# Attention scores and sums in two matmul passes instead of three, by stacked halves of k and paired halves of v

## The chip, the cores and the metric

The kernel runs on one core of one Trainium2 chip. The metric is the device time of one launch in microseconds (us), the median of three runs. A profiled execution is a run of its own, with its own time. TensorE, VectorE (DVE in rows), ScalarE (ACT), GpSimd (POOL) and SyncE (SP) each take their instructions in program order; between engines the kernel waits on semaphores.

## What is computed

A decoder trunk of two layers on 512 tokens of width 1024, in float32. The change lies in the attention of the second layer, 16 heads of 64 columns. Cut to what matters:

```
def stick_breaking_mixer(h, w_qkv, w_o):
    q, k, v = jnp.split(h @ w_qkv, 3, axis=-1)          # 16 heads of 64
    return stick_breaking_attention(q, k, v) @ w_o
...
# for query t, key s < t:
z = q.k / sqrt(64)
log_keep = where(s < t, -softplus(z), 0)
suffix = sum of log_keep over the keys between s and t
a = where(s < t, exp(log_sigmoid(z) + suffix), 0)
o = a @ v
```

All other stages (four gated feed-forward blocks, one convolution mixer, norms) are as before.

## The kernel before

Every float32 product is made from two rounded parts, x = x_hi + x_lo, where x_hi is the value rounded by a copy and x_lo is the rest from a subtraction. A product then takes three passes on TensorE: hi by hi, hi by lo, lo by hi (the helper `three`, L398 to L402). q and k of two neighbouring heads come out of one projection: 128 partitions, of which the even head has 0 to 63 and the odd head 64 to 127. Projection n is q of pair n // 2 where n is even, and k where it is odd.

Keys lie on partitions, queries on columns. For a head, only the queries from a key block on are computed: 512, 384, 256 and 128 columns for the four blocks of 128 keys, 1280 in all (`SCORES`).

Each engine has a loop over h from 0 to 17, written out by hand as a software pipeline:

- TensorE (L963): `scores(h)`, `suffix(h - 1)`, `attend(h - 2)`, `project(h + 3)`. From h = 13 on, pieces of the output projection (`out_part`) take the place of the projections. `scores` uses 64 rows of the array, since a head has 64 columns of q and k; all others use 128. `attend` takes the v of the pair as weights (128 columns) and so makes a sum for both heads of the pair, of which half the partitions belong to head h.
- ScalarE (L1459): absolute value, exponential and logarithm of head h into `keep`; the exponential `prob` of head h - 1, once `suffix` is done; `split_proj(h + 2)`, which rounds q or k; a copy of head h - 2's 64 partitions into `o_att`; in odd heads from 3 on, `split_out`, which rounds the pair's o over the spent columns of v; in odd heads also `split_static`, the rounding of a weight chunk (128x2048).
- VectorE (L2041): `scale_proj(h + 2)` takes the projection out of PSUM; in even heads `split_static`, the lower part of the weight chunk; `keep` of head h (maximum and sum); `proj_low(h + 2)`; `keep_hi` and `keep_lo`; `prob_hi` and `prob_lo` of head h - 1; in odd heads `split_out`.
- GpSimd (L2239): four masks on the diagonal blocks of `keep` of head h, then four on `prob` of head h - 1.

`keep`, `prob` and their parts have one buffer each, so the absolute value of head h waits for `keep_lo` of head h - 1.

## Time and profile before

| | us |
|---|---|
| median of three runs | 1890.79 |
| lowest and highest | 1887.05, 1893.06 |
| the profiled execution's own time | 1877.12 |
| its span, first to last instruction | 1875.4 |

The profiled execution was shorter than the three timed runs. Times in rows are microseconds from the start of its span. A row of a timeline gives start, duration, engine, line of the kernel and instruction; in square brackets stand the idle time of that engine just before, and what ended it. "128*128" is the part of the array that a matmul uses (rows by columns). PEld is the loading of weights, PE the matmul.

### The profile page before, as it was taken

The page shows a single profiled execution, that of the slowest core. Times are in us where ns is not written, and L with a number is a line of the kernel's source. Part 1 is how long each engine was busy: PE and PEld are TensorE (multiplying, and loading weights), DVE is VectorE, ACT ScalarE, POOL GpSimd, SP SyncE. Part 2 cuts the span into 40 slices and gives each one's busy share as a digit, 9 for nine tenths or more (in the row PEclk, how much of TensorE's full clock was granted, in tenths as well). Part 3 has the DMA queues.
Part 4 walks back from the last instruction along what each step waited for, and adds up shares of the span by engine and source line. Part 5 has one row for each costly group of instructions (what it writes and reads, how often), then busy time and mean ns, then how long its engine had stood idle before and what let it go on. Part 6 is the DMA issues. An engine that isn't in the chain of part 4 may idle for free.

```text
span 1875.4 us, 29435 instructions
## 1 busy us (share of the span) xinstructions
PE 1841.6 (98%) x11817; PEld 1647.8 (88%) x11817; DVE 1426.8 (76%) x1309; ACT 912.5 (49%) x1110; POOL 503.8 (27%) x379
## 2 busy tenths in 40 slices
PE   6999999999999999999999999999999999999998
PEld 6999988887789999888999998888888889999886
DVE  7898876589888879755889885654777688899753
ACT  6444543355275445444554453434655475455442
POOL 3344402200023443001344410221333223443021
PEclk8999999999999999999999999999999999999999
DMA  8788642232277786436778742222111277886321
GB/s 226 181 196 192 159 138 90 74 95 68 79 154 183 182 200 157 135 90 146 181 175 194 187 139 91 89 90 68 46 45 45 68 159 173 202 192 173 114 90 45
DMA packets 228251, 248.84 MB, mean 133 GB/s; under 512 B 7781, under 2 KB 196273, under 8 KB 227649
## 3 DMA queue, kind: packets, MB, share of 16 engines
q1 hardware_dynamic: 179232, 195.58, 34.0%
q0 software_dynamic: 48816, 51.98, 18.0%
q8 instruction: 62, 1.02, 0.2%
q14 instruction: 29, 0.23, 0.0%
q10 hardware_dynamic: 112, 0.03, 0.0%
HBM read 241.27 MB, written 2.10 MB: 130 GB/s over the span
## 4 chain that ended last, share of the span: by engine, by line
PE 78%; DVE 10%; ACT 4%; issue 3%; POOL 2%; DMA 2%; DVEq 0%; ACTq 0%; POOLq 0%
PE ps L604 34%; PE ps L400 13%; PE ps L401 13%; PE ps L402 13%; DVE w_lo L1541 3%; DVE y L1834 2%; DMA stage<-in_w_ffn_gate_dram 2%; PE ps L934 2%; POOL chain L2164 1%; PE ps L913 1%; PE ps L919 1%; ACT w_hi L1074 1%; DVE w_lo L1512 1%; PE ps L566 1%; ACT w_hi L1036 1%
## 5 line engine op out<-in xcount | busy, mean ns | idle before, releaser
L1541 DVE TENSOR_TENSOR w_lo<-stage,w_hi 128x1024 fp32r<-128x1024 f32 x264 | 435.5, 1662 | 19.4 <-ACT w_hi L1074 17.9
L604 PE MATMUL ps<-xs_hi,w_hi 128*128 128x256 f32 x2464 | 340.7, 280 | 10.7 <-ACT w_hi L1074 9.1
L604 PE MATMUL ps<-xs_lo,w_hi 128*128 128x256 f32 x2464 | 338.6, 279 | 2.6 <-DVE xs_lo L1752 1.9
L604 PE MATMUL ps<-xs_hi,w_lo 128*128 128x256 f32 x2464 | 338.7, 279 | 0.5 <-DVE w_lo L1541 0.2
L604 PEld LDWEIGHTS ps<-xs_hi,w_hi 128*128 128x128 f32 x2464 | 309.2, 189 | 13.5 <-issue 12.9
L604 PEld LDWEIGHTS ps<-xs_lo,w_hi 128*128 128x128 f32 x2464 | 308.8, 189 | 3.6 <-DVE xs_lo L1752 2.5
L604 PEld LDWEIGHTS ps<-xs_hi,w_lo 128*128 128x128 f32 x2464 | 308.6, 189 | 1.6 <-DVE w_lo L1541 1.5
L400 PE MATMUL ps<-xs_hi,w_hi 128*128 128x512 f32 x704 | 278.7, 396 | 0.7 <-issue 0.4
L401 PE MATMUL ps<-xs_lo,w_hi 128*128 128x512 f32 x704 | 278.2, 395 | 0.0
L402 PE MATMUL ps<-xs_hi,w_lo 128*128 128x512 f32 x704 | 278.2, 395 | 0.0
L1074 ACT ACTIVATE w_hi<-stage 128x1024 fp32r<-128x1024 f32 x176 | 181.3, 1055 | 161.5 <-DMA stage<-in_w_ffn_gate_dram 113.3
L1674 DVE TENSOR_TENSOR xs_lo<-hid,xs_hi 128x1024 fp32r<-128x1024 f32 x88 | 110.6, 1257 | 176.0 <-ACT xs_hi L1192 176.0
L1192 ACT ACTIVATE xs_hi<-hid 128x1024 fp32r<-128x1024 f32 x88 | 93.3, 1060 | 259.7 <-PE ps L402 254.8
L1074 ACT ACTIVATE w_hi<-chain 128x1024 fp32r<-128x1024 f32 x132 | 139.4, 1056 | 143.9 <-POOL chain L2164 128.8
L1541 DVE TENSOR_TENSOR w_lo<-chain,w_hi 128x1024 fp32r<-128x1024 f32 x132 | 160.6, 1218 | 54.5 <-ACT w_hi L1074 54.2
L2164 POOL TENSOR_TENSOR chain<-chain,stage 128x1024 f32<-128x1024 f32 x44 | 125.4, 2851 | 205.0 <-DVE w_lo L1541 205.0
L400 PEld LDWEIGHTS ps<-xs_hi,w_hi 128*128 128x128 f32 x704 | 132.2, 188 | 34.4 <-issue 2.2
L402 PEld LDWEIGHTS ps<-xs_hi,w_lo 128*128 128x128 f32 x704 | 132.2, 188 | 32.0
L401 PEld LDWEIGHTS ps<-xs_lo,w_hi 128*128 128x128 f32 x704 | 132.2, 188 | 31.4
L2158 POOL TENSOR_TENSOR chain<-chain,stage 128x1024 f32<-128x1024 f32 x40 | 109.0, 2724 | 183.1 <-DMA stage<-in_w_ffn_gate_dram 138.3
L2133 POOL TENSOR_TENSOR sq<-x_res 128x512 f32<-128x512 f32 x23 | 34.2, 1489 | 337.4 <-DVE x_res L1527 336.0
L2145 POOL DMA_DIRECT2D chain<-in_w_ffn_gate_dram x43 | 57.6, 1339 | 214.0 <-DMA chain<-in_w_ffn_up_dram 214.0
(240 smaller groups left out, 2705.0 us busy)
## 6 DMA issues: line engine op xcount, KB each, us to landing
stage<-in_w_ffn_up_dram SPq DMA_DIRECT2D x88, 512.0 KB, 4.1
stage<-in_w_ffn_gate_dram SPq DMA_DIRECT2D x88, 512.0 KB, 5.9
stage<-in_w_ffn_down_dram SPq DMA_DIRECT2D x88, 512.0 KB, 3.8
chain<-in_w_ffn_gate_dram POOLq DMA_DIRECT2D x47, 512.0 KB, 7.6
stage<-in_w_ffn_gate_dram POOLq DMA_DIRECT2D x44, 512.0 KB, 8.5
chain<-in_w_ffn_up_dram SPq DMA_DIRECT2D x43, 512.0 KB, 7.2
stage<-in_w_qkv_dram SPq DMA_DIRECT2D x24, 512.0 KB, 4.7
stage<-in_w_in_ab_dram SPq DMA_DIRECT2D x16, 512.0 KB, 4.6
```

Source lines behind the costliest of these rows:

```text
L400: pe.matmul(to, a_hi, b_hi, start=start, stop=False, skip_group_check=True)
L401: pe.matmul(to, a_hi, b_lo, start=False, stop=False, skip_group_check=True)
L402: return pe.matmul(to, a_lo, b_hi, start=False, stop=stop, skip_group_check=True)
L604: mm = pe.matmul(ps[:, bank + BANK_OF[item], t * HS:(t + 1) * HS], w[:, slot, (2 * k + t) * P:(2 * k + t + 1) * P], xs[:, PART_OF[item], k ...
L934: mm = pe.matmul(ps[:, 7, b * P:S], v[:, b, j * P:(j + 1) * P], part[:, KEY_OFF[b]:KEY_OFF[b] + KEY_COLS[b]], start=(n == 0 and b == 0), s ...
L1074: act.activation(w_hi[:, slot, :], raw(step, item), ACT.Copy).then_inc(item_hi_made, 1)
L1192: act.activation(xs_hi[:, PART_S2 + e % 2].rearrange("p k c -> p (k c)"), hid[:, 2 * pair:2 * pair + 2, :].rearrange("p a s -> p (a s)"), ...
L1541: dve.tensor_tensor(w_lo[:, slot, :], src, w_hi[:, slot, :].bitcast(F32), ALU.subtract).then_inc(item_lo_made, 1)
L1674: dve.tensor_tensor(xs_lo[:, part].rearrange("p k c -> p (k c)"), hid[:, 2 * pair:2 * pair + 2, :].rearrange("p a s -> p (a s)"), xs_hi[:, ...
L2145: pool.dma_start(step.chain().rearrange("p (k f) -> p k f", k=KH), gate_block(n, T3, step), accum_op=ALU.add).then_inc(t1_made, 16)
L2158: pool.tensor_tensor(step.chain(), step.chain(), raw(step, W22), ALU.add).then_inc(t2_made, 1)
L2164: pool.tensor_tensor(step.chain(), step.chain(), raw(step, W21), ALU.add).then_inc(t4_made, 1)
```

## The change

1. Scores in two passes. k_hi and k_lo of a head are stacked on the 128 partitions (`k_both`) and q_hi stands in both halves (`q_both`), so one pass of 128 rows makes k_hi by q_hi and k_lo by q_hi. A second pass of 64 rows makes k_hi by q_lo. For each key block the two follow each other.
2. Attention sums in two passes. `v_cat` holds v_hi and v_lo of one head side by side (64 + 64 columns), so the pass with prob_hi and the pass with prob_lo each make both products, on two halves of the partitions. The halves are then added: ScalarE copies the one to `sq` on the other's partitions (`o_moved`), and VectorE adds it to the other in PSUM (`add_o`, which now gives `o_copied`).
3. `keep` has two buffers, so the absolute value of head h waits for `keep_lo` of head h - 2.
4. `split_proj` becomes two copies of 64 partitions and stands behind the logarithm, ahead of the exponential `prob`. `proj_low` makes two subtractions of 64 partitions, and for q two moves of q_hi to the other half ahead of them.
5. `o_att` has two buffers instead of eight.

The diff (the buffers and the views are left out):

```diff
-                    mm = three(pe, zcols(h, b), qk_hi[r, j % 2, 1, b * P:(b + 1) * P],
-                               qk_lo[r, j % 2, 1, b * P:(b + 1) * P], qk_hi[r, j % 2, 0, b * P:S],
-                               qk_lo[r, j % 2, 0, b * P:S], start=(b < 3))
+                    r, keys = slice(r0, r0 + DH), slice(b * P, (b + 1) * P)
+                    pe.matmul(zcols(h, b), k_both[:, j % 2, h % 2, keys], q_both[:, j % 2, h % 2, b * P:S],
+                              start=(b < 3), stop=False, skip_group_check=True)
+                    mm = pe.matmul(zcols(h, b), k_both[r, j % 2, h % 2, keys], q_lo[r, j % 2, b * P:S],
+                                   start=False, stop=False, skip_group_check=True)
...
-                for n, (v, part) in enumerate(((v_hi, prob_hi), (v_lo, prob_hi), (v_hi, prob_lo))):
-                    if n == 2:
+                for n, part in enumerate((prob_hi, prob_lo)):
+                    if n == 1:
                         pe.wait_ge(prob_lo_made, h + 1)
                     for b in range(TT):
-                        mm = pe.matmul(ps[:, 7, b * P:S], v[:, b, j * P:(j + 1) * P],
+                        mm = pe.matmul(ps[:, 7, b * P:S], v_cat[:, b, h].rearrange("p a c -> p (a c)"),
...
             def split_proj(n):
                 act.wait_ge(proj_scaled, n + 1)
-                act.activation(qk_hi[:, (n // 2) % 2, n % 2, :], qk_f[:, :], ACT.Copy).then_inc(proj_hi_made, 1)
+                to = (k_both if n % 2 else q_both)[:, (n // 2) % 2]
+                act.activation(to[0:DH, 0, :], qk_f[0:DH, :], ACT.Copy)
+                act.activation(to[DH:P, 1, :], qk_f[DH:P, :], ACT.Copy).then_inc(proj_hi_made, 1)
...
-                    if h >= 1:
-                        act.wait_ge(keep_lo_made, h)
-                    step(act.activation(keep[:, :], zall(h), ACT.Abs))
+                    if h >= 2:
+                        act.wait_ge(keep_lo_made, h - 1)
+                    step(act.activation(keep[:, h % 2, :], zall(h), ACT.Abs))
...
+                if h + 2 < HEADS:
+                    split_proj(h + 2)
                 if 1 <= h <= HEADS:
                     act.wait_ge(suffix_summed, h)
                     if h >= 2:
                         act.wait_ge(prob_lo_made, h - 1)
                     act.activation(prob[:, :], zall(h - 1), ACT.Exp).then_inc(prob_made, 1)
-                if h + 2 < HEADS:
-                    split_proj(h + 2)
                 if h >= 2:
                     act.wait_ge(att_summed, h - 1)
-                    r = slice(DH * (h % 2), DH * (h % 2) + DH)
-                    act.activation(o_att[r, (h - 2) // 2, :], ps[r, 7, :], ACT.Copy).then_inc(o_copied, 1)
+                    r, other = slice(DH * (h % 2), DH * (h % 2) + DH), slice(DH - DH * (h % 2), P - DH * (h % 2))
+                    act.activation(sq[r, :], ps[other, 7, :], ACT.Copy).then_inc(o_moved, 1)
                 if h >= 3 and h % 2:
                     split_out((h - 3) // 2)
...
             def proj_low(n):
                 dve.wait_ge(proj_scaled, n + 1)
+                if n % 2 == 0:
+                    dve.tensor_copy(q_both[DH:P, (n // 2) % 2, 0, :], qk_f[0:DH, :])
+                    dve.tensor_copy(q_both[0:DH, (n // 2) % 2, 1, :], qk_f[DH:P, :])
                 dve.wait_ge(proj_hi_made, n + 1)
-                dve.tensor_tensor(qk_lo[:, (n // 2) % 2, n % 2, :], qk_f[:, :],
-                                  qk_hi[:, (n // 2) % 2, n % 2, :].bitcast(F32), ALU.subtract).then_inc(proj_lo_made, 1)
+                for e, (r, other) in enumerate(((slice(0, DH), slice(DH, P)), (slice(DH, P), slice(0, DH)))):
+                    hi = (k_both if n % 2 else q_both)[r, (n // 2) % 2, e, :].bitcast(F32)
+                    to = k_both[other, (n // 2) % 2, e, :] if n % 2 else q_lo[r, (n // 2) % 2, :]
+                    ins = dve.tensor_tensor(to, qk_f[r, :], hi, ALU.subtract)
+                ins.then_inc(proj_lo_made, 1)
...
+            def add_o(h):
+
+                r = slice(DH * (h % 2), DH * (h % 2) + DH)
+                dve.wait_ge(o_moved, h + 1)
+                if h >= 4:
+                    dve.wait_ge(o_lo_made, h // 2 - 1)
+                    dve.wait_ge(o_hi_made, h // 2 - 1)
+                dve.tensor_tensor(o_att[r, h // 2 % 2, :], ps[r, 7, :], sq[r, :], ALU.add).then_inc(o_copied, 1)
...
                     dve.tensor_tensor(prob_lo[:, :], prob[:, :], prob_hi[:, :].bitcast(F32),
                                       ALU.subtract).then_inc(prob_lo_made, 1)
+                if h >= 2:
+                    add_o(h - 2)
```

`split_out` on ScalarE waits, as before, for `o_copied` of both heads of its pair.

Where instructions stand now. TensorE, the scores of one head between a projection (L402, now L408) and the suffix sums (L913, now L919); before:

```order
L402 MATMUL ps<-xg_hi,w_lo 128x512
L400 MATMUL ps<-qk_hi 128x512
L401 MATMUL ps<-qk_lo,qk_hi 128x512
L402 MATMUL ps<-qk_hi,qk_lo 128x512
L400 MATMUL ps<-qk_hi 128x384
L401 MATMUL ps<-qk_lo,qk_hi 128x384
L402 MATMUL ps<-qk_hi,qk_lo 128x384
```

and now:

```order
L408 MATMUL ps<-xg_hi,w_lo 128x512
L907 MATMUL ps<-q_both,k_both 128x512
L909 MATMUL ps<-q_lo,k_both 128x512
L907 MATMUL ps<-q_both,k_both 128x384
L909 MATMUL ps<-q_lo,k_both 128x384
L907 MATMUL ps<-q_both,k_both 128x256
L909 MATMUL ps<-q_lo,k_both 128x256
```

L907 takes 128 rows of the array and L909 takes 64, so the two sizes alternate, where twelve matmuls of 64 rows stood together.

VectorE, from the taking out of a projection (`scale_proj`) in an even head to the one in the next; before:

```order
L2005 SCALAR_TENSOR_TENSOR qk_f<-ps,rinv 128x512
L1512 TENSOR_TENSOR w_lo<-stage,w_hi 128x2048
L2053 SCALAR_TENSOR_TENSOR keep<-ps,keep 128x1280
L2011 TENSOR_TENSOR qk_lo<-qk_f,qk_hi 128x512
L2060 CAST keep_hi<-keep 128x1280
L2062 TENSOR_TENSOR keep_lo<-keep,keep_hi 128x1280
L2070 CAST prob_hi<-prob 128x1280
L2072 TENSOR_TENSOR prob_lo<-prob,prob_hi 128x1280
L2005 SCALAR_TENSOR_TENSOR qk_f<-ps,rinv 128x512
```

and now:

```order
L2010 SCALAR_TENSOR_TENSOR qk_f<-ps,rinv 128x512
L1517 TENSOR_TENSOR w_lo<-stage,w_hi 128x2048
L2073 SCALAR_TENSOR_TENSOR keep<-ps,keep 128x1280
L2016 CAST q_both<-qk_f 64x512
L2017 CAST q_both<-qk_f 64x512
L2022 TENSOR_TENSOR q_lo<-qk_f,q_both 64x512 x2
L2080 CAST keep_hi<-keep 128x1280
L2082 TENSOR_TENSOR keep_lo<-keep,keep_hi 128x1280
L2090 CAST prob_hi<-prob 128x1280
L2092 TENSOR_TENSOR prob_lo<-prob,prob_hi 128x1280
L2043 TENSOR_TENSOR o_att<-ps,sq 64x512
L2010 SCALAR_TENSOR_TENSOR qk_f<-ps,rinv 128x512
```

Two moves and a second subtraction stand in front of `keep_hi`, and the addition of the two halves stands behind `prob_lo`.

ScalarE, from the exponential `prob` in an odd head to the absolute value in the next; before:

```order
L1471 ACTIVATE prob<-ps 128x1280
L1436 ACTIVATE qk_hi<-qk_f 128x512
L1477 ACTIVATE o_att<-ps 64x512
L1445 ACTIVATE v_hi<-o_att 128x4x128
L1036 ACTIVATE w_hi<-stage 128x2048
L1464 ACTIVATE keep<-ps 128x1280
```

and now:

```order
L1478 ACTIVATE prob<-ps 128x1280
L1482 ACTIVATE sq<-ps 64x512
L1451 ACTIVATE v_cat<-o_att 128x4x128
L1040 ACTIVATE w_hi<-stage 128x2048
L1469 ACTIVATE keep<-ps 128x1280
```

The rounding of o (L1445, now L1451) reads what ScalarE itself had written just before; now it reads what VectorE's addition writes.

## Rows read from the trace of the kernel before

**Rows 1.** Page, part 1: busy us, share of the span, instructions
```profile
...
PE 1841.6 (98%) x11817; PEld 1647.8 (88%) x11817; DVE 1426.8 (76%) x1309; ACT 912.5 (49%) x1110; POOL 503.8 (27%) x379
```

**Rows 2.** Windows inside attention: busy us of each engine, clock, DMA share, GB/s
```profile
...
1360.00:1400.00 40.00, 40.00 (x218) 34.16 (x216) 29.80 (x27) 21.49 (x21) 12.98 (x24) 1.00 0.18 53
```

**Rows 3.** Timeline, TensorE, one head: start us, duration us, instruction
```profile
...
1371.26 0.40 PE L401 MATMUL ps<-xg_lo,w_hi 128*128 128x512 f32 x1
1371.50 0.39 PE L402 MATMUL ps<-xg_hi,w_lo 128*128 128x512 f32 x1
1371.82 0.49 PE L400 MATMUL ps<-qk_hi 64*128 64x512 f32 x1
1372.15 0.39 PE L401 MATMUL ps<-qk_lo,qk_hi 64*128 64x512 f32 x1
...
1373.68 0.27 PE L402 MATMUL ps<-qk_hi,qk_lo 64*128 64x128 f32 x1
1373.88 0.85 PE L913 MATMUL ps<-keep_hi,neg_tri 128*128 128x512 f32 x3
...
1376.59 0.80 PE L934 MATMUL ps<-prob_hi,v_hi 128*128 128x512 f32 x4
...
1378.50 0.45 PE L400 MATMUL ps<-xg_hi,w_hi 128*128 128x512 f32 x1
```

**Rows 4.** Timeline, TensorE's weight loads, same head
```profile
...
1371.81 0.18 PEld L400 LDWEIGHTS ps<-qk_hi 64*128 64x128 f32 x1 [0.36 <-issue]
```

**Rows 5.** Timeline, VectorE, an even head
```profile
...
1387.27 2.28 DVE L1512 TENSOR_TENSOR w_lo<-stage,w_hi 128x2048 fp32r<-128x2048 f32 x1
1390.28 1.49 DVE L2053 SCALAR_TENSOR_TENSOR keep<-ps,keep 128x1280 f32<-128x1280 f32 x1 [0.73 <-ACT keep L1466]
1391.99 0.69 DVE L2011 TENSOR_TENSOR qk_lo<-qk_f,qk_hi 128x512 fp32r<-128x512 f32 x1 [0.22 <-ACT qk_hi L1436]
1393.41 0.83 DVE L2060 CAST keep_hi<-keep 128x1280 fp32r<-128x1280 f32 x1 [0.73 <-POOL keep L2208]
1394.28 1.49 DVE L2062 TENSOR_TENSOR keep_lo<-keep,keep_hi 128x1280 fp32r<-128x1280 f32 x1
1396.20 0.83 DVE L2070 CAST prob_hi<-prob 128x1280 fp32r<-128x1280 f32 x1 [0.43 <-POOL prob L2208]
1397.07 1.49 DVE L2072 TENSOR_TENSOR prob_lo<-prob,prob_hi 128x1280 fp32r<-128x1280 f32 x1
```

**Rows 6.** Timeline, ScalarE, absolute values of two even heads
```profile
...
1361.56 1.25 ACT L1464 ACTIVATE keep<-ps 128x1280 f32<-128x1280 f32 x1 [3.81 <-PE ps L402]
...
1386.39 1.25 ACT L1464 ACTIVATE keep<-ps 128x1280 f32<-128x1280 f32 x1 [3.81 <-PE ps L402]
```

**Rows 7.** Timeline, GpSimd, four masks at a time
```profile
...
1391.84 1.48 POOL L2208 TENSOR_SCALAR_AFFINE_SELECT keep<-keep 128x128 f32<-128x128 f32 x4 [8.08 <-DVE keep L2053]
1393.28 2.89 POOL L2208 TENSOR_SCALAR_AFFINE_SELECT prob<-prob 128x128 f32<-128x128 f32 x4
...
1490.76 1.03 POOL L2208 TENSOR_SCALAR_AFFINE_SELECT prob<-prob 128x128 f32<-128x128 f32 x4 [7.57 <-ACT prob L1471]
```

**Rows 8.** Groups by form: xcount, busy us, mean ns, idle before
```profile
...
L1036 ACT ACTIVATE w_hi<-stage 128x2048 fp32r<-128x2048 f32 x28 | 53.4, 1907 | 47.8 <-PE ps L402 47.8
...
L1477 ACT ACTIVATE o_att<-ps 64x512 f32<-64x512 f32 x16 | 9.4, 589 | 21.9 <-PE ps L934 21.8
...
L1445 ACT ACTIVATE v_hi<-o_att 128x512 fp32r<-128x512 f32 x8 | 5.1, 635 | 0.3
...
L1527 DVE SCALAR_TENSOR_TENSOR x_res<-ps,x_res 128x512 f32<-128x512 f32 x56 | 36.8, 685 | 21.1 <-PE ps L402 21.1
...
L2011 DVE TENSOR_TENSOR qk_lo<-qk_f,qk_hi 128x512 fp32r<-128x512 f32 x16 | 11.1, 696 | 6.3 <-ACT qk_hi L1436 6.3
...
L1713 DVE TENSOR_TENSOR x_sums<-x_gain 128x256 f32<-128x256 f32 x8 | 3.4, 423 | 1.6 <-ACT x_gain L1269 1.6
```

More of the change, by code:

```diff
@@ L185, in trunk_kernel @@
             prob_lo = sb("prob_lo", [P, SCORES], F32R, att_scope)
-            keep = sb("keep", [P, SCORES], scope=att_scope)
+            keep = sb("keep", [P, 2, SCORES], scope=att_scope)
             keep_hi = sb("keep_hi", [P, SCORES], F32R, att_scope)
             keep_lo = sb("keep_lo", [P, SCORES], F32R, att_scope)
-            o_att = sb("o_att", [P, DT, S], scope=att_scope)
-            v_hi = sb("v_hi", [P, TT, D], F32R, att_scope)
-            v_lo = sb("v_lo", [P, TT, D], F32R, att_scope)
+            o_att = sb("o_att", [P, 2, S], scope=att_scope)
+            v_cat = sb("v_cat", [P, TT, HEADS, 2, DH], F32R, att_scope)
         mixer_scope.close()
@@ L392, in gate_block, with o_split @@
             return w.rearrange("(k two p) f -> p two k f", two=2, p=P)[:, odd, :, bass.ds(step.count(2 * P, 0), 2 * P)]
+        def o_split(j):
+            both = v_cat[:, :, 2 * j:2 * j + 2].rearrange("p t h a c -> p t (h a c)")
+            return both[:, :, 0:P], both[:, :, P:2 * P]
         def rows_of(w, k0, k1, cols):
@@ L944, in out_tile @@
                     pe.wait_ge(o_lo_made, k0 + k + 1)
-                    cols = slice((k0 + k) * P, (k0 + k + 1) * P)
                     mm = three(pe, ps[:, bank, :].rearrange("p (t c) -> p t c", t=TT), *tile(n % 2, 4 * k + q % 4),
-                               v_hi[:, :, cols], v_lo[:, :, cols], start=(k == 0), stop=(k == 3))
+                               *o_split(k0 + k), start=(k == 0), stop=(k == 3))
                 if k_to < 4:
@@ L1430, in split_v @@
                 for t in range(TT):
-                    act.activation(v_hi[:, t, half * 512:(half + 1) * 512], ps[:, 4 - 4 * half + t, :], ACT.Copy,
-                                   scale=tok_rinv[:, t:t + 1]).then_inc(v_hi_made, 1)
+                    act.activation(v_cat[:, t, 8 * half:8 * half + 8, 0], ps[:, 4 - 4 * half + t, :].rearrange("p (h c) -> p h c", h=8),
+                                   ACT.Copy, scale=tok_rinv[:, t:t + 1]).then_inc(v_hi_made, 1)
             def split_proj(n):
                 act.wait_ge(proj_scaled, n + 1)
-                act.activation(qk_hi[:, (n // 2) % 2, n % 2, :], qk_f[:, :], ACT.Copy).then_inc(proj_hi_made, 1)
+                to = (k_both if n % 2 else q_both)[:, (n // 2) % 2]
+                act.activation(to[0:DH, 0, :], qk_f[0:DH, :], ACT.Copy)
+                act.activation(to[DH:P, 1, :], qk_f[DH:P, :], ACT.Copy).then_inc(proj_hi_made, 1)
             def zall(h):
@@ L1461, in _ @@
                     act.wait_ge(scores_summed, h + 1)
-                    if h >= 1:
-                        act.wait_ge(keep_lo_made, h)
-                    step(act.activation(keep[:, :], zall(h), ACT.Abs))
-                    step(act.activation(keep[:, :], keep[:, :], ACT.Exp, scale=-1.0))
-                    act.activation(keep[:, :], keep[:, :], ACT.Ln, bias=1.0).then_inc(log1p_made, 1)
+                    if h >= 2:
+                        act.wait_ge(keep_lo_made, h - 1)
+                    step(act.activation(keep[:, h % 2, :], zall(h), ACT.Abs))
+                    step(act.activation(keep[:, h % 2, :], keep[:, h % 2, :], ACT.Exp, scale=-1.0))
+                    act.activation(keep[:, h % 2, :], keep[:, h % 2, :], ACT.Ln, bias=1.0).then_inc(log1p_made, 1)
+                if h + 2 < HEADS:
+                    split_proj(h + 2)
                 if 1 <= h <= HEADS:
@@ L1991, in v_low @@
                     dve.wait_ge(v_hi_made, 4 * half + t + 1)
-                    cols = slice(half * 512, (half + 1) * 512)
-                    dve.scalar_tensor_tensor(v_lo[:, t, cols], ps[:, 4 - 4 * half + t, :], tok_rinv[:, t:t + 1],
-                                             v_hi[:, t, cols].bitcast(F32), ALU.mult,
+                    heads = slice(8 * half, 8 * half + 8)
+                    dve.scalar_tensor_tensor(v_cat[:, t, heads, 1], ps[:, 4 - 4 * half + t, :].rearrange("p (h c) -> p h c", h=8),
+                                             tok_rinv[:, t:t + 1], v_cat[:, t, heads, 0].bitcast(F32), ALU.mult,
                                              ALU.subtract).then_inc(v_lo_made, 1)
@@ L2052, in _ @@
                     dve.wait_ge(log1p_made, h + 1)
-                    dve.scalar_tensor_tensor(keep[:, :], zall(h), 0.0, keep[:, :], ALU.max, ALU.add).then_inc(keep_made, 1)
+                    dve.scalar_tensor_tensor(keep[:, h % 2, :], zall(h), 0.0, keep[:, h % 2, :], ALU.max, ALU.add).then_inc(keep_made, 1)
                     if h + 2 < HEADS:
@@ L2059, in _ @@
                         dve.wait_ge(suffix_summed, h)
-                    dve.tensor_copy(keep_hi[:, :], keep[:, :]).then_inc(keep_hi_made, 1)
+                    dve.tensor_copy(keep_hi[:, :], keep[:, h % 2, :]).then_inc(keep_hi_made, 1)
                     dve.wait_ge(keep_hi_made, h + 1)
-                    dve.tensor_tensor(keep_lo[:, :], keep[:, :], keep_hi[:, :].bitcast(F32),
+                    dve.tensor_tensor(keep_lo[:, :], keep[:, h % 2, :], keep_hi[:, :].bitcast(F32),
                                       ALU.subtract).then_inc(keep_lo_made, 1)
@@ L2241, in _ @@
                     pool.wait_ge(keep_made, h + 1)
-                    mask_diagonals(keep, ALU.is_gt, keep_masked)
+                    mask_diagonals(keep[:, h % 2], ALU.is_gt, keep_masked)
                 if h >= 1:
```

19 lines of the change are left out of this document (9 added, 10 removed).

## The prediction, made before the changed kernel ran

> **What bounds the kernel now.** I first read the busy shares of the whole page: TensorE is busy for 98% of the span, VectorE 76%, ScalarE 49% [rows 1]. Then the busy time of a stretch inside attention: 40.00 of 40 us on TensorE, 29.80 on VectorE, 21.49 on ScalarE, 12.98 on GpSimd, at granted clock 1.00, the 2.4 GHz level [rows 2]. So today TensorE sets the pace of attention. Last I followed one head through the timeline of each engine, since the change touches all four.
>
> Two successive even heads start their absolute value on ScalarE at 1361.56 and 1386.39 [rows 6]: 24.83 us a pair, 12.42 a head. On TensorE a head is scores, suffix sums of the head before, attention sum of the one before that, and a projection. A pass of attention (512, 384, 256 and 128 columns) costs 0.63: three passes fill 1376.59 to 1378.50 [rows 3]. The scores have the same columns in three passes, yet from the last projection matmul, 1371.50, to the first suffix matmul, 1373.88, there are 2.38 us; without that projection matmul's own 0.24 this is 2.14, and the first suffix matmul still carries its weight load of some 0.1: about 2.25, where three passes would be 1.9. The rest lies where matmuls of 64 rows meet matmuls of 128. That is 0.35 for two switches. At the first, the starts run 1371.50, 1371.82, 1372.15: 0.65 for two steps that take 0.24 each elsewhere, and its weight load is not fetched ahead but comes 0.36 after the one before had ended [rows 3, 4]. I price a switch at 0.18.
>
> VectorE walks through a head in a fixed order, each step soon after the other: its keep at 1390.28, last result (prob_lo) over at 1398.56 [rows 5]. That is the engine to watch: it ends each head just when TensorE has the next scores ready.
>
> **TensorE's part.** The third pass goes from the attention sum: -0.63 a head. It goes from the scores too, but of the eight matmuls left, every second one has 64 rows and the others 128, so there are eight switches for two. Scores then cost 2 x 0.63 + 8 x 0.18 = 2.7 against 2.25: +0.45. The bounds of a switch are nothing (then -0.63) and 0.25: at the second one 128 columns, which need 0.06 (a quarter of the 0.24 of 512), have 0.20 to the next load and its 0.1 (+1.0). I take 0.18, which entry and sum both show. Net -0.18 a head, -3 us over sixteen: most of TensorE's own gain is gone before any other engine is asked. The trace shows switches only singly, two a head. The Trainium skill, TensorEngine Tiling (Array Packing), Tiling Modes, Key Properties, says that a change of tiling mode drains TensorE. By that rule each of the eight drains and the sum is the -3 us; if alternating cost nothing it would be 16 x (-1.27) = -20 us.
>
> **What VectorE gets.** For a pair of heads: one subtraction of 128x512 becomes two of 64x512, in each head. Time goes with the columns (256 columns 0.42, 512 columns 0.69 [rows 8]), so half the partitions save nothing: +0.69 a head. For each q, two moves of 64x512 to the other half: a rounding of 1280 columns takes 0.83 [rows 5], and with the 0.15 that is left at no columns by the two subtractions, 512 take 0.42 each; the bound above is a subtraction's 0.69, below 0.35. Each head's two halves of o are added with one operand in PSUM: 0.69 by the addition to x [rows 8]. A pair gets 1.38 + 0.84 + 1.38 = 3.6 us. By busy time alone it fits: it has 29.80 of 40 us now, 18.5 a pair [rows 2], and 22.1 is under 24.8. The busy share is no reason to wait; the order is.
>
> **The wait that is added.** ScalarE copies one half of o to sq, VectorE adds the other half, and this add stands behind prob_lo at the end of its head. In every odd head from 3 on, ScalarE rounds the pair's o (split_out), and now has to wait for that add. In the old code it waited only for its own copy. Queued behind it on ScalarE are a weight split of 1.91 and then the absolute value of the next even head. VectorE's keep of that head waits for the logarithm, and so the two engines form a ring over a pair of heads, into which TensorE hardly enters:
> - Absolute value to keep, even head: 3.9 (1386.39 to 1390.28 [rows 5, 6]). scale_proj and split_static of VectorE (0.69 and 2.28) lie beside this.
> - VectorE's even head from keep to its add: 1.49 + 2 x 0.42 + 2 x 0.69 + 0.83 + 1.49 + 0.43 (its wait for the masked prob, as now) + 0.83 + 1.49 + 0.69 = 9.5, about 0.3 of steps between, and 0.2 of waiting for GpSimd (below): 10.0.
> - VectorE's odd head, from scale_proj to its add: 0.69 in front, no moves, and 0.7 of waiting for GpSimd: 10.3. Its logarithm is ready by then.
> - ScalarE: split_out 0.63, weight split 1.91 [rows 8], steps 0.1: 2.65.
>
> Sum 26.8 for a pair that takes 24.8 now: +2.0. The second keep buffer lets ScalarE write the next head early, but not before the wait in front of it; q and k split behind the logarithm costs 1.2 on ScalarE (two of about 0.6) in front of the exponential of prob, and the masks of keep cover it.
>
> The waits for GpSimd: four diagonal masks take 1.03 with VectorE idle, 1.48 with a subtraction of 0.69 beside them, and 2.89 beside a rounding and a subtraction that together take 2.32 [rows 5, 7]. So a mask gets through only between VectorE's steps. With 2.2 us of moves and subtractions beside them the masks of keep end 0.2 behind these; with 1.38, two masks are still to come: 0.7. Now the wait is 0.73 too [rows 5], but with a shorter step in front.
>
> **The sum.** Up to head 3 TensorE still leads: four scores at +0.45, one attention sum at -0.63: +1.2. The first odd head that waits for its add, from its absolute value to the next: 3.9 + 9.6 + 2.65 = 16.15 against 12.42: +3.7. Then five pairs, from the absolute value of head 4 to that of head 14, at +2.0: +10. Behind head 14 I take no change: the last add (0.7 more in front of the final split) is about what the shorter attention passes give back; 2 us either way. In front of the loop the dearer splits of the first q and k and the written halves of v lie beside TensorE's projections of v. Sum +14.9, 15 us.
>
> The profiled execution spans 1875.4 and took 1877.1; the three runs have their median at 1890.8, 13.7 above it. I carry the difference over: 1890.8 + 15 = **1906 us**. About 0.3%, 5.7 us, is what can be told from no change.
>
> **The rivals.**
> - *TensorE's pitch still decides (not slower).* If the ring closes within 24.5 a pair, the waits on it fall into slack and only TensorE's -3 is left, and +0.7 at the end: 1888.5. For it speaks VectorE's idle quarter [rows 2]; against it that ScalarE stands still while it waits. It decides once the ring loses 2.3 us, that is once VectorE's 3.6 of new work in a pair (with its 0.9 of mask waits) costs less than half of what I take. Chance 0.12.
> - *As meant.* A switch costs nothing when modes alternate, and the ring closes in 22: -20 + 0.7, 1871. Against it are both entry rows and the ring. Chance 0.05.
> - *No price for switches, but the ring holds.* Only the four heads up to head 3 gain, 4 x 1.08: +10.6, 1901. Chance 0.10.
> - *The masks are not held up* by the added moves: -0.7 at head 3 and -0.9 in each pair: +9.9, 1901. The rows with 1.48 and 2.89 speak against it. Chance 0.13.
> - *The moves to the other half cost 0.69*, as the subtractions: +0.54 a pair, +2.7: 1908.5. No row shows such a move. Chance 0.12.
> - My forecast as it stands: 0.48.
>
> **How the numbers follow.** All cases but the first two are slower by over 0.3% (8.9 to 18 us): 0.83. The first lies within 0.3%: 0.12. The second is faster: 0.05. The range 1893 to 1914 leaves out the first two cases and takes in the bounds of the rest (lowest 1900, highest 1909 with 2 us at the end and the 3 us by which the runs of before scatter).
>
> **What would show it.** Eight score matmuls a head that start 0.26 to 0.42 apart, the load of each behind the end of the one before. On ScalarE the rounding of o into v_cat with an idle time of 5 to 6 us in front, released by VectorE's add, and the next absolute value behind the end of its scores by some 3 us. Absolute values of even heads 26 to 27.5 apart. On TensorE a wait of about 2 us in front of the attention sum in every second head, released by VectorE, where there is none now. It would be wrong if the ring shows idle time on VectorE within its heads that I don't have, or closes within TensorE's own time: then the additions, moves or subtractions on 64 partitions were cheaper than on 128, which the first rows of these groups would tell.

## The result and the profile after

The changed kernel is slower: 1905.36 us (median of 5 runs, 1901.46 to 1914.16) against 1890.79 (5 runs, 1887.05 to 1893.06), ratio 1.0103 with a 95% interval of [1.0083, 1.0123]. The forecast was 1906 in 1893 to 1914.

The profiled execution of after took 1914.16 and spans 1912.2 us, 36.8 more than that of before. Only part of it is the change. From the absolute value of head 0 to the last matmul of the output tiles the traces show 1293.24 to 1519.71 before (226.5) and 1303.66 to 1550.69 after (247.0): **+20.6 us**. That lies within what the interval of the ratio makes of 1890 (15.7 to 23.3); the two medians stand closer together, 14.6 apart. The rest of the 36.8 lies in the other stages and comes and goes between executions: in the twelve kernels below, whose earlier stages are the same code, head 0 starts anywhere from 1285.7 to 1298.8. One of the twelve executions of all_defer_early below took 2572.9 us at a granted clock of 0.65 and is left out of its ratio. All that follows is read inside attention.

Part 1 of the page after (busy us, share of the span, instructions) still shows TensorE at 98%, as [rows 1] do:

```profile
PE 1865.5 (98%) x11689; PEld 1656.0 (87%) x11689; DVE 1452.4 (76%) x1357; ACT 925.0 (48%) x1126; POOL 513.2 (27%) x379
```

So the busy share of the whole span does not tell who leads in attention, which is 247 of its 1912 us. The starts of the absolute values do. ScalarE's timeline after, from the absolute value of head 8 (1406.24) to that of head 10 (1432.29), in part:

```profile
1406.24 1.22 ACT L1469 ACTIVATE keep<-ps 128x1280 f32<-128x1280 f32 x1
...
1423.07 0.59 ACT L1482 ACTIVATE sq<-ps 64x512 f32<-64x512 f32 x1
1429.94 0.63 ACT L1451 ACTIVATE v_cat<-o_att 128x512 fp32r<-128x512 f32 x1 [6.28 <-DVE o_att L2043]
1430.48 1.90 ACT L1040 ACTIVATE w_hi<-stage 128x2048 fp32r<-128x2048 f32 x1
1432.29 1.22 ACT L1469 ACTIVATE keep<-ps 128x1280 f32<-128x1280 f32 x1
```

The pair takes 26.05 where [rows 6] have 24.83. ScalarE stands still for 6.28 us in front of the rounding of o, released by VectorE's addition (L2043), and the weight split and the next absolute value come right behind. VectorE over the same pair:

```profile
1410.11 1.49 DVE L2073 SCALAR_TENSOR_TENSOR keep<-ps,keep 128x1280 f32<-128x1280 f32 x1 [1.44 <-ACT keep L1471]
1411.63 0.42 DVE L2016 CAST q_both<-qk_f 64x512 fp32r<-64x512 f32 x1
1412.07 0.42 DVE L2017 CAST q_both<-qk_f 64x512 fp32r<-64x512 f32 x1
1412.50 1.39 DVE L2022 TENSOR_TENSOR q_lo<-qk_f,q_both 64x512 fp32r<-64x512 f32 x2
1414.13 0.84 DVE L2080 CAST keep_hi<-keep 128x1280 fp32r<-128x1280 f32 x1 [0.24 <-DVE q_lo L2022]
...
1416.93 0.83 DVE L2090 CAST prob_hi<-prob 128x1280 fp32r<-128x1280 f32 x1 [0.43 <-POOL prob L2230]
1417.79 1.49 DVE L2092 TENSOR_TENSOR prob_lo<-prob,prob_hi 128x1280 fp32r<-128x1280 f32 x1
1419.20 0.68 DVE L2043 TENSOR_TENSOR o_att<-ps,sq 64x512 f32<-64x512 f32 x1
1419.80 0.67 DVE L2010 SCALAR_TENSOR_TENSOR qk_f<-ps,rinv 128x512 f32<-128x512 f32 x1
1420.40 1.47 DVE L2073 SCALAR_TENSOR_TENSOR keep<-ps,keep 128x1280 f32<-128x1280 f32 x1
1421.90 1.39 DVE L2022 TENSOR_TENSOR k_both<-qk_f,k_both 64x512 fp32r<-64x512 f32 x2
1424.03 0.83 DVE L2080 CAST keep_hi<-keep 128x1280 fp32r<-128x1280 f32 x1 [0.74 <-DVE k_both L2022]
...
1429.21 0.69 DVE L2043 TENSOR_TENSOR o_att<-ps,sq 64x512 f32<-64x512 f32 x1
```

This is the ring of the prediction, closed: VectorE waits for ScalarE's logarithm at 1410.11 (1.44 idle), goes through two heads with 1.8 us of waits (0.24, 0.74 and 0.43 in each head, of which one is shown), and ends its second addition at 1429.90, 0.04 before ScalarE's rounding starts. The waits of 0.24 and 0.74 in front of keep_hi, put down to VectorE's own subtraction, end where GpSimd's masks of keep do (1414.05 and 1423.94):

```profile
1411.67 2.38 POOL L2230 TENSOR_SCALAR_AFFINE_SELECT keep<-keep 128x128 f32<-128x128 f32 x4 [10.91 <-DVE keep L2073]
...
1421.94 2.00 POOL L2230 TENSOR_SCALAR_AFFINE_SELECT keep<-keep 128x128 f32<-128x128 f32 x4 [5.04 <-DVE keep L2073]
```

On TensorE the eight score matmuls of one head and the first suffix sums behind them:

```profile
1426.97 0.40 PE L907 MATMUL ps<-q_both,k_both 128*128 128x512 f32 x1
1427.30 0.50 PE L909 MATMUL ps<-q_lo,k_both 64*128 64x512 f32 x1
1427.73 0.44 PE L907 MATMUL ps<-q_both,k_both 128*128 128x384 f32 x1
...
1429.34 0.32 PE L909 MATMUL ps<-q_lo,k_both 64*128 64x128 f32 x1
1429.59 0.85 PE L919 MATMUL ps<-keep_hi,neg_tri 128*128 128x512 f32 x3
```

They start 0.25 to 0.43 apart, 2.62 from the first to the suffix, where [rows 3] have 0.24 for a step of 512 columns inside one shape.

TensorE's waits in attention after (what it waited for: us in total, times, longest us):

```profile
PE ps L406 <- DVE qk_f L2010: 4.6, 1, 4.6
PE ps L406 <- DVE x_res L1532: 4.1, 2, 3.2
PE ps L939 <- DVE o_att L2043: 3.4, 3, 1.8
```

The first was not in the prediction, nor what stands behind it. Windows of 2 us around it (start:end, length, then busy us and count of PE, PEld, DVE, ACT, POOL; granted clock; DMA share; GB/s):

```profile
1466.00:1468.00 2.00, 1.98 (x7) 1.11 (x6) 1.76 (x2) 0.00 (x0) 2.00 (x4) 1.00 0.00 0
1468.00:1470.00 2.00, 0.00 (x0) 0.00 (x0) 1.53 (x3) 1.95 (x2) 0.96 (x2) 1.00 0.00 0
1470.00:1472.00 2.00, 0.00 (x0) 0.00 (x0) 2.00 (x3) 1.83 (x2) 0.00 (x0) 0.58 0.00 0
1472.00:1474.00 2.00, 1.40 (x3) 1.16 (x4) 0.54 (x1) 1.26 (x2) 0.00 (x0) 0.50 0.00 0
1474.00:1476.00 2.00, 2.00 (x6) 1.57 (x5) 0.00 (x0) 0.00 (x0) 0.00 (x0) 0.50 0.00 0
1476.00:1478.00 2.00, 2.00 (x7) 1.54 (x7) 0.26 (x1) 0.00 (x0) 0.00 (x0) 0.72 0.00 0
```

TensorE is idle for 4.6 us, and its granted clock shows 0.50, the 1.2 GHz level, from inside the wait until about 1477; 6 or 7 matmuls pass in 2 us. The windows of before show 1.00 all through attention; those of after show 0.50 in five places (around 1315, 1369, 1417, 1474 and 1521), which come up again below.

The 20.6 us by place, from the starts of the absolute values (heads counted from 0):

| stretch | before | after | difference | predicted |
|---|---|---|---|---|
| head 0 to 3 | 31.08 | 33.73 | +2.65 | +1.2 |
| head 3 to 4 | 12.40 | 15.80 | +3.4 | +3.7 |
| head 4 to 12, four pairs | 99.34 | 105.13 | +5.8 | +8 |
| head 12 to 14 | 26.32 | 31.99 | +5.7 | +2 |
| head 14 to the last output tile | 57.33 | 60.38 | +3.05 | 0 |

The four pairs took 26.02, 27.03, 26.05 and 26.03.

### The profile page after: what moved, and what is told of

Read it like the earlier page. It is cut to its first block, busy times and chain, and to the rows that moved or that the text cites. A ratio compares the mean times of both kernels' runs of the same rounds, so it can differ in the third digit from the quotient of the medians.

```text
span 1912.2 us, 29246 instructions
## 1 busy us (share of the span) xinstructions
PE 1865.5 (98%) x11689; PEld 1656.0 (87%) x11689; DVE 1452.4 (76%) x1357; ACT 925.0 (48%) x1126; POOL 513.2 (27%) x379
## 4 chain that ended last, share of the span: by engine, by line
PE 78%; DVE 10%; ACT 5%; POOL 3%; issue 3%; DMA 2%; DVEq 0%; ACTq 0%; POOLq 0%
PE ps L610 39%; PE ps L406 12%; PE ps L407 12%; PE ps L408 12%; DVE y L1839 2%; DMA stage<-in_w_ffn_gate_dram 2%; DVE w_lo L1546 1%; POOL prob L2230 1%; POOL keep L2230 1%; ACT w_hi L1040 1%; DVE w_lo L1517 1%; DVE keep L2073 1%; PE ps L572 1%; ACT w_hi L1078 1%; POOL chain L2186 1%
## 5 line engine op out<-in xcount | busy, mean ns | idle before, releaser
L610 PE MATMUL ps<-xs_hi,w_hi 128*128 128x256 f32 x2464 | 345.7, 282 | 10.1 <-ACT w_hi L1078 9.7
L610 PE MATMUL ps<-xs_lo,w_hi 128*128 128x256 f32 x2464 | 343.4, 281 | 2.6 <-DVE xs_lo L1757 1.9
L610 PE MATMUL ps<-xs_hi,w_lo 128*128 128x256 f32 x2464 | 343.5, 281 | 2.2 <-DVE w_lo L1546 2.2
L610 PEld LDWEIGHTS ps<-xs_hi,w_hi 128*128 128x128 f32 x2464 | 313.7, 190 | 13.3 <-issue 11.9
L610 PEld LDWEIGHTS ps<-xs_lo,w_hi 128*128 128x128 f32 x2464 | 313.3, 190 | 3.6 <-DVE xs_lo L1757 2.5
L408 PE MATMUL ps<-xs_hi,w_lo 128*128 128x512 f32 x704 | 278.2, 395 | 0.0
L2186 POOL TENSOR_TENSOR chain<-chain,stage 128x1024 f32<-128x1024 f32 x44 | 126.3, 2871 | 198.2 <-DVE w_lo L1546 198.2
L406 PEld LDWEIGHTS ps<-xs_hi,w_hi 128*128 128x128 f32 x704 | 132.2, 188 | 32.7 <-issue 0.6
L408 PEld LDWEIGHTS ps<-xs_hi,w_lo 128*128 128x128 f32 x704 | 132.2, 188 | 32.0
L407 PEld LDWEIGHTS ps<-xs_lo,w_hi 128*128 128x128 f32 x704 | 132.2, 188 | 31.6
L2180 POOL TENSOR_TENSOR chain<-chain,stage 128x1024 f32<-128x1024 f32 x40 | 103.3, 2582 | 208.7 <-DMA stage<-in_w_ffn_gate_dram 152.6
L2167 POOL DMA_DIRECT2D chain<-in_w_ffn_gate_dram x43 | 57.6, 1340 | 216.3 <-DMA chain<-in_w_ffn_up_dram 216.3
```

Of the source, the lines that this page charges most:

```text
L406: pe.matmul(to, a_hi, b_hi, start=start, stop=False, skip_group_check=True)
L407: pe.matmul(to, a_hi, b_lo, start=False, stop=False, skip_group_check=True)
L408: return pe.matmul(to, a_lo, b_hi, start=False, stop=stop, skip_group_check=True)
L610: mm = pe.matmul(ps[:, bank + BANK_OF[item], t * HS:(t + 1) * HS], w[:, slot, (2 * k + t) * P:(2 * k + t + 1) * P], xs[:, PART_OF[item], k ...
L2167: pool.dma_start(step.chain().rearrange("p (k f) -> p k f", k=KH), gate_block(n, T3, step), accum_op=ALU.add).then_inc(t1_made, 16)
L2180: pool.tensor_tensor(step.chain(), step.chain(), raw(step, W22), ALU.add).then_inc(t2_made, 1)
```

## The experiments

**Theory A**: first the ring between ScalarE and VectorE sets the pair of heads; behind it stands TensorE's pitch, which the alternation of 64-row and 128-row matmuls has made only a little shorter. **Theory B**: the alternation (or what it does to TensorE) is the loss, and the ring's idle times are slack. From first_grouped on, Theory B often names VectorE's whole work as the bound instead. The twelve kernels ran four at a time, each four on one chip beside before, and a ratio is to that before; one whose interval leaves out 1 tells a change, however small. "Attention" is the time of the profiled execution from the absolute value of head 0 to the start of the last output tile's last matmul (before 226.5, after 247.0); "pairs" are the distances of even absolute values in heads 4 to 12.

| kernel | ratio [95%] | attention | pairs |
|---|---|---|---|
| add_first | 1.0022 [1.0003, 1.0042] | 230.9 | 24.55 |
| grouped | 1.0113 [1.0087, 1.0138] | 242.2 | 26.02 |
| sums_alone | 1.0061 [1.0037, 1.0086] | 234.2 | 24.5 to 26.1 |
| scores_alone | 1.0078 [1.005, 1.0105] | 237.0 | 25.81 |
| first_grouped | 0.9963 [0.9943, 0.9983] | 220.1 | 22.71 |
| sums_first | 0.9973 [0.9955, 0.9992] | 221.2 | 23.58 |
| sums_first_defer | 1.001 [0.999, 1.0029] | 224.2 | 23.58 |
| all_defer | 0.9971 [0.9947, 0.9995] | 220.3 | 22.3 to 22.6 |
| early_last | 1.0068 [1.0047, 1.009] | 238.3 | 26.0 to 27.0 |
| dose | 1.0119 [1.0084, 1.0154] | 247.0 | 26.4 to 27.0 |
| first_grouped_early | 0.996 [0.9939, 0.9981] | 215.3 | 22.72 |
| all_defer_early | 0.9963 [0.9939, 0.9987] | 217.8 | 22.3 to 22.6 |

**add_first: the ring opened.** VectorE adds the halves of o ahead of prob_hi.

```diff
+                if h >= 2:
+                    add_o(h - 2)
                 if 1 <= h <= HEADS:
                     dve.wait_ge(prob_masked, h)
...
-                if h >= 2:
-                    add_o(h - 2)
```

> The changed kernel with one edit: in each head VectorE's add of the two halves of o stands ahead of the rounding of prob (prob_hi) instead of behind prob_lo. Same instructions, same count. Theory A (the ring: ScalarE's rounding of o waits for that add, and the next logarithm is queued behind it): the add ends some 2.8 us earlier in each odd head, the ring of a pair of heads falls from the 26.0 us of the changed kernel to about 23.3, below TensorE's 24.5, so TensorE leads again: 5 us below the kernel before to 3 above it (0.997 to 1.002), even heads 24.4 to 24.6 us apart, idle time ahead of the rounding of o about 3 us instead of 6.3, granted clock 1.00 in most of attention. Theory B (the loss is TensorE's own: alternating 64 and 128 rows costs more than priced and brings the granted clock down): no gain, ratio to before 1.007 to 1.012 as now.

```profile
1387.07 1.22 ACT L1469 ACTIVATE keep<-ps 128x1280 f32<-128x1280 f32 x1
...
1409.28 0.63 ACT L1451 ACTIVATE v_cat<-o_att 128x512 fp32r<-128x512 f32 x1 [3.76 <-DVE o_att L2043]
...
1411.62 1.22 ACT L1469 ACTIVATE keep<-ps 128x1280 f32<-128x1280 f32 x1
```

The pairs fall to 24.55, ScalarE's idle time in front of the rounding to 3.76, and TensorE no longer waits for o_att. Of the 20.6 us 16.1 are gone: 9.8 in heads 3 to 12, 3.2 between heads 12 and 14, where the wait for qk_f falls to 2.2, and 3.2 behind head 14. What stays, 4.4, lies in heads 0 to 3 (+2.6) and 12 to 14 (+2.5), each with a place at half clock. A holds. 24.55 is also what TensorE should need by A: 24.83 less twice (0.63 - 0.48) = 24.53, the 0.48 from scores_alone below.

**grouped: the alternation taken out, the ring left.** Four matmuls of 128 rows, then four of 64.

```diff
                 for b in range(TT):
                     pe.matmul(zcols(h, b), k_both[...], q_both[...], ...)
+                for b in range(TT):
                     mm = pe.matmul(zcols(h, b), k_both[r, ...], q_lo[r, ...], ...)
```

> The changed kernel with one edit: a head's four score matmuls of 128 rows stand together, then its four of 64 rows, so two switches a head instead of eight. Theory A: the ring over ScalarE and VectorE leads, so TensorE's shorter scores turn into waiting: a pair of heads stays at 26 us or more, 0 to 4 us faster than the changed kernel, still 1.006 to 1.011 of before; the scores of a head take about 1.6 us instead of 2.6, and TensorE's waits grow by what that saves. Theory B (TensorE's own alternation is the loss): 10 us or more back, 1.003 or less.

Pairs of 26.02 as in the changed kernel, no gain in the ratio; the 4.8 us that attention is shorter in the trace lie in heads 0 to 4 (3.7) and in the pair that had taken 27.03. TensorE now has less to do and waits instead:

```profile
PE ps L942 <- DVE o_att L2046: 7.7, 4, 1.9
PE ps L406 <- DVE qk_f L2013: 5.8, 2, 5.4
PE ps L406 <- DVE x_res L1535: 5.3, 2, 3.2
PE ps L922 <- DVE keep_hi L2083: 3.2, 3, 1.7
```

B as the leading cause falls.

**scores_alone and sums_alone: one half of the change each.** The first is the kernel before with the scores in two alternating passes (q_both, k_both, their moves and subtractions), the second the changed kernel with the three passes of before for the scores.

```diff
 # scores_alone, on before
-                    mm = three(pe, zcols(h, b), qk_hi[...], qk_lo[...], qk_hi[...], qk_lo[...], start=(b < 3))
+                    pe.matmul(zcols(h, b), k_both[...], q_both[...], ...)
+                    mm = pe.matmul(zcols(h, b), k_both[r, ...], q_lo[r, ...], ...)
 # sums_alone, on after: the same lines the other way
```

> The kernel before with the scores' part alone: stacked k, q in both halves, scores in two passes that alternate; attention sums in three passes and o copied by ScalarE alone, one keep buffer. Theory A: no add, so no ring; TensorE leads and pays 0.45 a head for its switches: 12.9 us a head, 6 to 10 us slower than before (1.003 to 1.005), TensorE without waits and at granted clock 1.00. Theory B: the alternation with all its loss is here, 14 us or more slower (1.007 or more), with granted clock below 1.00 in attention. If a switch cost nothing: 8 us faster.

The pitch is 12.90 a head from head 3 on, +0.48, with hardly a wait of TensorE: the alternation by itself costs what was predicted (+0.45). The ratio, 1.0078, lies in B's range and not in A's, but its interval reaches down to 1.005; the trace has 10.5 us more in attention than before, just above A's 6 to 10. B's sign, a granted clock below 1.00, shows in one place only, from 1450 to 1456.

> The changed kernel with the scores as before (three passes of 64 rows, q and k split into hi and lo of 128 partitions, no moves); attention sums in two passes, the add, both keep buffers and the place of the split stay. Theory A: the ring loses the two moves (0.84) and two subtractions (1.4) and what the masks wait, from 26.0 to about 23.5 to 25 a pair, against TensorE's 24.8 - 1.3 = 23.5: between the two, 2 us faster to 6 slower than before (0.999 to 1.003), with the idle time ahead of the rounding of o still there. Theory B: no alternation, so TensorE's 0.63 a head is saved: 8 to 10 us faster than before (0.995 to 0.996).

1.0061 is above both theories. The pairs are 24.5 and once 26.1 where TensorE alone would need 23.58 (sums_first, below), so the ring is there without the moves too (the 26.1 is taken up under TensorE's own wait, below); the rest is a wait of 4.1 for qk_f and one of 3.3 in the output tiles, with the clock at 0.50 behind both. The expectation had neither.

**first_grouped, sums_first: what is left once the ring is open.** first_grouped is add_first and grouped together; sums_first is add_first and sums_alone together.

> The changed kernel with VectorE's addition of the two halves of o ahead of the rounding of the probabilities, and with the four 128-row score matmuls before the four 64-row ones. With the ring open, TensorE's own pitch decides (24.55 us a pair with the addition first), and the grouping takes some 0.4 us a head from it that it could not take with the ring closed. Theory A (first the ring, then the pitch): Abs of even heads 23.7 to 24.1 us apart, ratio 0.996 to 1.000. Theory B (the 24.55 of the run with the addition first was itself set by VectorE, not by TensorE): still 24.4 to 24.6 apart, TensorE waits more, ratio 1.001 to 1.004.

> The changed kernel with the old three-pass scores (no moves, one subtraction, one rounding) and VectorE's addition of the two halves of o ahead of the rounding of the probabilities: the attention pass's two passes without the ring. Theory A: TensorE's pitch is 12.42 less 0.63 a head, so Abs of even heads 23.6 to 24.0 us apart, some 8 us less in attention, ratio 0.994 to 0.998. Theory B (a chain over VectorE of some 24.5 us a pair remains, whatever TensorE needs): 24.4 to 24.6 apart, ratio 0.999 to 1.003.

Both are faster than before, by 0.4% and 0.3%. 23.58 is 24.83 less 2 x 0.63: the attention pass's gain whole. With the scores in two grouped passes it is 22.71, less than A had expected (23.7 to 24.1). The TensorE of all_defer, busy for 22.00 of 22 us, shows what a grouped score costs:

```profile
1416.43 0.74 PE L908 MATMUL ps<-q_both,k_both 128*128 128x512 f32 x4
1417.11 0.85 PE L912 MATMUL ps<-q_lo,k_both 64*128 64x512 f32 x4
1417.88 0.85 PE L922 MATMUL ps<-keep_hi,neg_tri 128*128 128x512 f32 x3
```

1.45 from the first score to the suffix against 2.62 alternating: 1.17 for six switches fewer, 0.195 each. The pitches say the same: (24.55 - 22.3) / 2 = 1.12, 0.19 each. I had written "some 0.4" into the expectation, which was the loss of alternating against three passes, not the price of six switches.

**sums_first_defer, all_defer: the split of o one head later**, on ScalarE and on VectorE; all_defer has add_first and grouped as well.

```diff
-                if h >= 3 and h % 2:
-                    split_out((h - 3) // 2)
+                if h >= 4 and h % 2 == 0:
+                    split_out((h - 4) // 2)
+                elif h == HEADS + 1:
+                    split_out(DT - 1)
```

> As the run before, with ScalarE's and VectorE's split of a finished pair of o moved to the next, even head. What was left of the ring in the odd heads is gone. Theory A: Abs of even heads 23.6 to 23.8 us apart, ratio 0.993 to 0.997, no idle time in front of ScalarE's rounding of o. Theory B (a chain over VectorE remains): no change against the run before.

> The changed kernel with three edits: addition of o ahead of the rounding of the probabilities, the split of a finished pair of o one head later, and the score matmuls grouped by rows. Theory A: TensorE's pitch decides, 12.42 less 0.63 and 0.1 less again for scores in two passes with one switch each way, Abs of even heads 23.5 to 24.0 apart, ratio 0.994 to 0.999. Theory B: VectorE's added work of 3.6 us a pair holds the pair at 24.4 or more, ratio 1.000 to 1.004.

The pairs move as A says: none to win in sums_first (it was at TensorE's pitch already), 22.71 to 22.3 in all_defer. But the last split now comes late: TensorE waits 3.4 us in one piece for v_cat in the output tiles, and the sum is no better (sums_first_defer, at 1.001 against A's 0.993 to 0.997, is worse than expected).

**dose: more VectorE work in the ring.** Two further moves of 64x512 in every even head, into a tile that nothing reads then.

```diff
                     dve.tensor_copy(q_both[0:DH, (n // 2) % 2, 1, :], qk_f[DH:P, :])
+                    dve.tensor_copy(rms[DH:P, :], qk_f[0:DH, :])
+                    dve.tensor_copy(rms[0:DH, :], qk_f[DH:P, :])
```

> The changed kernel with two more moves of 64x512 of VectorE in every even head, right behind the two it has, into a tile that nothing reads then. Theory A (ring ScalarE to VectorE sets the pair of heads): 2 x 0.42 = 0.84 us of VectorE enter the ring, of which up to 0.24 go into its wait there: Abs of even heads 26.6 to 26.9 us apart instead of 26.05, 6 to 7 pairs of them, some 4 us, ratio 1.011 to 1.014. Theory B (TensorE's own work sets the pair): no change, 26.05 and 1.009 to 1.011.

Three of the four pairs are 26.43: +0.4, between the expectations, the direction of A. VectorE shows where the other half went: with 0.42 each the moves take up the wait of 0.24 in front of keep_hi, and 0.25 of the one in front of prob_hi, which is 0.18 now:

```profile
1431.88 0.42 DVE L2019 COPY rms<-qk_f 64x512 f32<-64x512 f32 x1
1432.32 1.39 DVE L2024 TENSOR_TENSOR q_lo<-qk_f,q_both 64x512 fp32r<-64x512 f32 x2
1433.74 0.83 DVE L2082 CAST keep_hi<-keep 128x1280 fp32r<-128x1280 f32 x1
...
1436.27 0.83 DVE L2092 CAST prob_hi<-prob 128x1280 fp32r<-128x1280 f32 x1 [0.18 <-POOL prob L2232]
```

0.84 - 0.24 - 0.25 = 0.35. The timed ratio (1.0119) cannot tell it from after (1.0103), and attention as a whole is 247.0 in both, since heads 0 to 4 (-0.8) and the stretch behind head 14 (-1.3) came out shorter; the pairs do tell it.

**early_last: the wait ahead of the first output tile.** TensorE writes the first output tile into the bank of the last projection, so it waits until VectorE has scaled that one; VectorE did so at the top of head 13, behind all of head 12. Here it does it in head 12.

```diff
-                if h + 2 < HEADS:
+                if h + 2 < HEADS - 1:
                     scale_proj(h + 2)
...
                         proj_low(h + 2)
+                if h == HEADS - 4:
+                    scale_proj(HEADS - 1)
```

> The changed kernel with one edit: VectorE scales the last key projection (its qk_f for head 15) in head 12, right behind the subtractions of the query projection, instead of at the top of head 13. Theory A (the wait of 4.6 us ahead of the first output tile is VectorE's lateness at the one place where TensorE asks for the scaled projection at once): that wait falls below 1 us, Abs 12 to Abs 14 from 32.0 to 27 to 28 us, some 4 us less in all, ratio 1.007 to 1.009. Theory B (the pair of heads 12 and 13 is long because of what ScalarE's ring holds up anyway): the wait moves to the suffix sum or to the attention sum, Abs 12 to Abs 14 stays above 30, ratio 1.009 to 1.012.

The wait is gone, head 12 to 14 takes 26.07 instead of 31.99, and head 14 to the end 57.6 instead of 60.4, though TensorE still waits there for x_res (4.9 in all): no window behind the start of head 12 is below clock 1.00 now. A's account of this place holds, and the 3 us of the tail go with the half clock, not with the waits. The ratio fell to 1.0068, while the trace is 8.7 us shorter.

**first_grouped_early, all_defer_early: the edits together.**

> Three edits on the changed kernel: the addition of the halves of o ahead of the rounding of the probabilities, score matmuls grouped by rows, and the last key projection scaled in head 12. Theory A: even Abs 22.7 apart as without the third edit, and the wait of 4.3 us ahead of the first output tile gone: ratio 0.992 to 0.996. Theory B (the third edit only moves the wait): 0.995 to 0.998.

> As the run before, with the split of a finished pair of o one head later: even Abs 22.2 to 22.6 apart. Theory A: 0.992 to 0.996, the tail losing what the pairs gain, since the last split then stands in front of the output tiles (a wait of 3 to 4 us there). Theory B: 0.990 to 0.993, if that last wait has other work of TensorE ahead of it.

In first_grouped_early the wait is gone: head 12 to 14 takes 24.18 instead of first_grouped's 29.11, and the stretch behind takes 1.5 more. Attention falls to 215.3, 11.2 under before; the ratio 0.996 [0.9939, 0.9981] is the lowest found and its interval holds the 0.994 that 11.2 us would be, but it does not stand apart from first_grouped's and does not decide between the theories. all_defer_early loses in the tail what its pairs gain, as above.

## Why the prediction came out right

**Switches.** 0.18 was taken; 0.19 was measured on six of them, and +0.48 a head for alternating scores against the +0.45 of the sum (scores_alone). The rule of the Trainium skill, TensorEngine Tiling (Array Packing), Tiling Modes, Key Properties, that a change of mode drains the engine agrees with these rows.

**VectorE's new work.** All four rows came as priced: moves 0.42, two subtractions 1.39, additions 0.68 to 0.69. The rival with moves at 0.69 falls.

**The ring.** Shown by add_first (opened: pairs of 24.55), grouped (TensorE relieved: pairs of 26.02 still) and dose (VectorE burdened: pairs of 26.43). Its parts over heads 8 and 9: absolute value to keep 3.87 (predicted 3.9), VectorE's even head 9.77 (10.0), its odd head 10.02 (10.3), ScalarE 2.39 (2.65). The sum of 26.05 against 26.8 was mis-sized because I added durations and an allowance for steps between them. In the rows some successors start before the duration is over: 0.60 after an addition that reads 0.68 (1419.20, 1419.80), 1.41 after a subtraction that reads 1.49 (1417.79, 1419.20), 1.81 after a weight split that reads 1.90 (1430.48, 1432.29). Distances of starts should have been taken. GpSimd's waits, 0.24 and 0.74, were predicted as 0.2 and 0.7; the rival with masks that are not held up falls (its sum should read +9.7, not +9.9). In the pair of 27.03 VectorE also waited 0.89 for the odd head's logarithm, which I had called ready.

**TensorE's own wait** was predicted at 2 us in every second head in front of the attention sum; it shows three times, 3.4 in all. A pair leaves TensorE 26.05 - 24.55 = 1.5 of slack, and in two of the four pairs the half clock took from it (around 1369 and 1417): TensorE counts as busy there, only slower. Around 1417 the slack was enough. Around 1369 a wait of 1.79 stood in front of it as well, the scores of head 7 came late, and VectorE stood for its logarithm:

```profile
1394.34 1.49 DVE L2073 SCALAR_TENSOR_TENSOR keep<-ps,keep 128x1280 f32<-128x1280 f32 x1 [0.89 <-ACT keep L1471]
```

That is the pair of 27.03. early_last, dose and sums_alone each have one such longer pair (27.04, 27.04, 26.08), always the one behind a half-clock place that follows a wait of 1.7 to 1.8, with VectorE standing 0.92, 0.52 and 1.51 at this instruction. The same wait without the half clock (dose at 1359.47, sums_alone at 1398.92) left the next pair as it was. No run was made to test this apart.

**What was missing.** "Behind head 14 I take no change", and the pair 12 to 14 as any other. Both are wrong: +3.05 and +5.7. There TensorE asks for VectorE's scaled projection at once, and VectorE's longer head makes it late by 4.6 us; early_last takes this edge away: heads 12 to 14 are 5.9 shorter, and the stretch behind head 14 is 2.8 shorter, since the half clock around 1521 is gone too. Why it is gone is open, for the wait of 3.2 in front of it stays. In the first heads 1.45 more than predicted came with the half clock around 1315: first_grouped_early, with no such window there, has 18.92 for head 0 to 2, as before, and first_grouped, the same code in those heads but with one, 20.27. The five differences, +1.45, -0.3, -2.2, +3.7 and +3.05, add up to the 5.7 between the 14.9 of the sum and the 20.6 of the traces. That 1905.36 lies within 1 us of 1906 is therefore in part luck: the forecast of the total was closer than its terms, of which the pairs were put too high and the end at nothing. The execution that the 20.6 is read from is also the longest of its five, with a granted clock of 0.987 over its span where the others have 0.988 to 0.991.

**The rivals on the other side.** TensorE's pitch decides only after add_first's edit; "as meant" needed a free switch, which the rows exclude.

Open is why the granted clock falls at a place in one kernel and not in another with the same code there (first_grouped and first_grouped_early in head 0). The last split of o in the deferred versions was not moved elsewhere. The second buffer of keep and the two buffers of o_att were not tried alone; in the rows above, the additions start without a wait for a buffer.

## What to carry to other kernels

Where a copy is replaced by an operation on another engine, look at what stands ahead of it in that engine's order and who waits for its result: here the changed attention took 20.6 us more than before with one addition behind 2.3 us of rounding and subtraction, and 4.4 more with it ahead of them. When passes over TensorE's array are saved by a second matmul shape, keep matmuls of one shape together, and price the switches one by one. Follow a lengthened engine to the edges of the loop too, where the other engine asks for its result without a head of slack.
